# Attention bias as runs of 876 bytes on SyncE's queue, unfolded on VectorE; the first weight tile in two halves

## The chip, the cores and the metric

The kernel runs on one core of one Trainium2 chip. The metric is the device time of one execution in microseconds. A run's time is the median of several executions; the profile is of one execution, taken by the hardware profiler.

## The reference

A two-layer encoder trunk for 256 tokens of width 1024, in float32. Each layer normalises its input, makes queries, keys, values and gates by one projection, runs three attentions, mixes them by sigmoid gates, and adds a feed-forward block: a dense one in the first layer, eight experts of which two are taken in the second. What the change touches is the bias and the mask of the first attention (four heads, a grid of 4 x 64 tokens), and the opening of the first projection:

```python
def neighbourhood_attention(q, k, v, rpb):      # rpb: (heads, 15, 31)
    ...
    c = jnp.arange(GRID_W)                       # 64 columns
    col_start = jnp.clip(c - kw // 2, 0, GRID_W - kw)
    col_mask = (c[None, :] >= col_start[:, None]) & (c[None, :] < col_start[:, None] + kw)
    ...
    dr_idx = key_rows - r[:, None] + NA_WIN_ROWS - 1
    dc_idx = jnp.clip(c[None, :] - c[:, None], -(kw - 1), kw - 1) + NA_WIN_COLS - 1
    bias = rpb.astype(jnp.float32)[:, dr_idx[:, None, :, None], dc_idx[None, :, None, :]]
    sc = jnp.where(col_mask[:, None, :], sc + bias, NEG_INF)

def reference(x, norm_gains, w_in, ...):
    for layer in range(DEPTH):
        h = rms_norm(x, norm_gains[layer, 0])
        proj = h @ w_in[layer]
        ...
```

## The kernel before, in words

Products in the two attention layers and in the dense feed-forward are made from three matmuls each: both operands are split into a high part (a cast to float32r) and a low part (what the cast left over), and `product` issues high x high, high x low and low x high. The weights come as 93 tiles of 128 x 2048 floats (the list `DENSE`; the tiles of `w_branch` are 1536 wide), through a ring of six raw slots (`DENSE_RING`) and three slots for high parts. SyncE issues the loads in the order of the list; from the seventh on each waits until TensorE has used the tile whose slot it takes (`w_used`). ScalarE casts the high part when the tile has landed (`Splitter.dense`, `split_hi`, L508), VectorE subtracts it to get the low part (`split_lo`, L515), and TensorE waits for the low part (`dense_tile`). One projection group of 512 columns takes two tiles, of four chunks of 128 input rows each; for a tile TensorE does 4 chunks x 2 token blocks x 3 matmuls of 512 columns.

The opening of the program is written out by hand on each engine. ScalarE squares the two blocks of x (L840), GpSimd makes the powers (`norm_power`, L724 and L725), VectorE scales x (`norm_apply`, L1068), TensorE transposes it (`norm_transposes`, L1490), ScalarE makes the high part of each transposed chunk (`hT_hi`, L852), VectorE its low part (L1077), and `attention` starts the projection (L1476 to L1478). On ScalarE the cast of tile 0 stands ahead of the eight input chunks, and on VectorE the low part of tile 0 does. Later come ScalarE's squares of the heads (`qkv_out`, L869), VectorE's sums of them (`head_sums`, L1086), GpSimd's powers (`head_power`) and VectorE's rotary steps (`qk_norm_rope`).

The bias is stored reversed in both of its last axes, so that a partition's row is a forward run of the table. GpSimd loads it (`load_bias`, L716) in 16 DMAs a layer, one for each grid row of queries and head: 64 partitions x 4 key rows x 64 floats, runs of 256 bytes. GpSimd then adds the column mask in place (`bias_mask`, L763, 2048 columns), after its first `head_power` in layer 0 and, for layer 1, in the middle of the feed-forward. In layer 0 the loads are issued behind the first `norm_power`. `masked_scores` on VectorE adds the bias to the scores (L1165), one instruction of 2 x 256 columns a head.

## Time and profile before

| | us |
|---|---|
| median of 3 runs | 1497.49 (1496.57 to 1500.15) |
| the profiled execution | 1494.15 |
| its span, first to last instruction | 1492.4 |
| TensorE (PE) busy | 1388.7 |
| VectorE (DVE) busy | 477.2 |
| ScalarE (ACT) busy | 344.8 |
| GpSimd (POOL) busy | 102.5 |

The profile names engines PE, PEld (TensorE's weight loads), DVE, ACT, POOL and SP (SyncE); a "q" behind the name is the engine's instruction queue, where DMAs are issued. L12 is line 12 of the kernel. A row of a timeline gives the start from the span's beginning, the duration, the engine, the line, the operation with its output and inputs by their names in the program, the shapes, and in brackets how long the engine was idle before it and what ended that. Matmuls are pipelined, so their durations overlap. "q1" is the DMA queue that SyncE issues on, "q0" GpSimd's.

### The profile page before, as it was taken

Reading aid. Unit: us, or ns where it says so; the run is one execution under the profiler, and the core shown is the slowest. Engines: PE = TensorE matmul, PEld = TensorE weight load, DVE = VectorE, ACT = ScalarE, POOL = GpSimd, SP = SyncE. Lnnn points to the kernel's source line nnn. Section 1 sums busy time; section 2 is a strip of 40 time slices with the busy share of each in tenths; the row PEclk is TensorE's granted clock in tenths of the full one; section 3 lists DMA queues with packets and bytes.
Section 4 is the critical chain, followed back from the end, with each engine's and each line's share of the span. In section 5 each row is a group of like instructions: output and inputs, shape, how many; then the busy total and the mean of one; then the engine's idle time right before and its main releaser. Section 6 shows DMA issues by size and latency. Waiting matters only on the chain.

```text
span 1492.4 us, 31419 instructions
## 1 busy us (share of the span) xinstructions
PE 1388.7 (93%) x14205; PEld 864.9 (58%) x14205; DVE 477.2 (32%) x697; ACT 344.8 (23%) x502; POOL 102.5 (7%) x128
## 2 busy tenths in 40 slices
PE   6999999999999999799997777999999999999765
PEld 4898889999878889535533113335345345345122
DVE  4775685555468668502000000010020020010021
ACT  4545753333454566200000000000000000000000
POOL 5502000010032000300000000000000000000100
PEclk9999999999999999899999999999999999999998
DMA  9645455655555427799999999999999999999995
GB/s 292 214 148 128 132 193 198 243 201 198 175 165 176 134 93 295 298 362 400 419 417 418 420 418 418 419 417 418 419 418 418 418 418 419 399 418 418 414 417 213
DMA packets 134938, 470.11 MB, mean 315 GB/s; under 512 B 10160, under 2 KB 66384, under 8 KB 106128
## 3 DMA queue, kind: packets, MB, share of 16 engines
q1 hardware_dynamic: 131248, 457.10, 78.6%
q0 software_dynamic: 2176, 6.29, 1.8%
q10 hardware_dynamic: 1376, 4.66, 0.8%
q8 instruction: 113, 1.85, 0.5%
q14 instruction: 25, 0.20, 0.0%
HBM read 462.38 MB, written 9.57 MB: 316 GB/s over the span
## 4 chain that ended last, share of the span: by engine, by line
PE 70%; SPq 17%; DMA 6%; DVE 4%; issue 1%; POOL 1%; ACT 1%; DVEq 0%; ACTq 0%; POOLq 0%
PE bank L1782 22%; PE bank L1804 12%; PE bank L1476 11%; PE bank L1477 10%; PE bank L1478 10%; SPq L616 9%; SPq L621 6%; DMA w_hi<-in_moe_w_down 2%; DMA w_slot<-in_moe_w_gu 1%; DMA w_slot<-in_w_in 1%; DMA w_slot<-in_moe_w_down 1%; SPq L661 1%; PE bank L1512 1%; PE bank L1541 1%; DVE w_slot_lo L515 1%
## 5 line engine op out<-in xcount | busy, mean ns | idle before, releaser
L1782 PE MATMUL bank<-w_slot,a 128*32 128x384 f32 (+1 forms) x4704 | 455.8, 540 | 34.5 <-DMA w_slot<-in_moe_w_gu 33.8
L1782 PEld LDWEIGHTS bank<-w_slot,a 128*32 128x32 f32 x4704 | 151.6, 110 | 333.9 <-issue 249.1
L515 DVE TENSOR_TENSOR w_slot_lo<-w_slot,w_hi_lo 128x2048 fp32r<-128x2048 f32 (+1 forms) x93 | 209.3, 2258 | 108.0 <-ACT w_hi_lo L508 107.2
L508 ACT CAST w_hi_lo<-w_slot 128x2048 fp32r<-128x2048 f32 (+1 forms) x93 | 174.0, 1877 | 126.5 <-PE bank L1478 113.3
L1383 DVE TENSOR_TENSOR a<-a,bank 128x512 f32<-128x512 f32 (+1 forms) x16 | 9.9, 620 | 585.4 <-PE bank L1782 585.4
L1804 PE MATMUL bank<-w_slot,b 128*32 128x256 f32 x2688 | 152.0, 380 | 13.3 <-DMA w_slot<-in_moe_w_down 13.3
L1476 PE MATMUL bank<-w_hi_lo,a_lo 128*128 128x512 f32 x312 | 123.3, 395 | 9.5 <-DVE a_lo L1077 4.7
L1804 PEld LDWEIGHTS bank<-w_slot,b 128*32 128x32 f32 x2688 | 85.6, 110 | 78.0 <-DMA w_slot<-in_moe_w_down 25.6
L1476 PE MATMUL bank<-b_lo,w_hi_lo 128*128 128x256 f32 x448 | 127.0, 283 | 0.8 <-DVE b_lo L1077 0.8
L1477 PE MATMUL bank<-b_lo,w_hi_lo 128*128 128x256 f32 x448 | 126.8, 283 | 0.0
L1478 PE MATMUL bank<-b_lo,w_slot_lo 128*128 128x256 f32 x448 | 126.8, 283 | 0.0
L1477 PE MATMUL bank<-w_slot_lo,a_lo 128*128 128x512 f32 x312 | 122.6, 393 | 0.0
L1478 PE MATMUL bank<-w_hi_lo,a_lo 128*128 128x512 f32 x312 | 122.3, 392 | 0.0
L1476 PE MATMUL bank<-a_lo,w_hi_lo 128*128 128x256 f32 x384 | 112.1, 292 | 1.3 <-DVE w_slot_lo L515 1.3
L1477 PE MATMUL bank<-a_lo,w_hi_lo 128*128 128x256 f32 x384 | 108.5, 283 | 0.0
L1478 PE MATMUL bank<-a_lo,w_slot_lo 128*128 128x256 f32 x384 | 108.4, 282 | 0.0
L1031 ACT ACTIVATE a<-bank 128x512 f32<-128x512 f32 (+1 forms) x16 | 8.7, 544 | 420.2 <-PE bank L1782 420.2
L1476 PEld LDWEIGHTS bank<-b_lo,w_hi_lo 128*128 128x128 f32 x448 | 85.9, 192 | 1.6 <-issue 1.1
L1477 PEld LDWEIGHTS bank<-b_lo,w_hi_lo 128*128 128x128 f32 x448 | 85.9, 192 | 0.5
L1478 PEld LDWEIGHTS bank<-b_lo,w_slot_lo 128*128 128x128 f32 x448 | 85.9, 192 | 0.0
L1804 PE MATMUL bank<-w_slot,a 128*32 128x256 f32 x1344 | 77.6, 384 | 7.8 <-DMA w_slot<-in_moe_w_down 7.6
L1476 PEld LDWEIGHTS bank<-a_lo,w_hi_lo 128*128 128x128 f32 x384 | 73.3, 191 | 11.2 <-issue 8.5
(196 smaller groups left out, 1241.1 us busy)
## 6 DMA issues: line engine op xcount, KB each, us to landing
w_slot<-in_moe_w_gu SPq DMA_DIRECT2D x112, 1024.0 KB, 26.1
w_slot<-in_moe_w_gu SPq DMA_DIRECT2D x112, 768.0 KB, 19.3
w_slot<-in_moe_w_down SPq DMA_DIRECT2D x80, 1024.0 KB, 23.8
w_slot<-in_w_in SPq DMA_DIRECT2D x44, 1024.0 KB, 5.1
w_slot<-in_ffn_w_gu SPq DMA_DIRECT2D x22, 1024.0 KB, 5.0
w_hi<-in_moe_w_gu SPq DMA_DIRECT2D x16, 1024.0 KB, 26.6
w_slot<-in_moe_w_down SPq DMA_DIRECT2D x32, 512.0 KB, 24.0
w_hi<-in_moe_w_down SPq DMA_DIRECT2D x16, 1024.0 KB, 22.7
```

The costliest lines, as they stand in the source:

```text
L508: nc.scalar.copy(hi_slot[n % HI_RING][:, 0:WIDTH[n]], raw[:, 0:WIDTH[n]]).then_inc(hi_ready, 1)
L515: eng.tensor_tensor(lo, raw, hi, ALU.subtract).then_inc(lo_ready, 1)
L616: sp.dma_start(raw_slot[slot][:, 0:width], moe_w_gu[0, e][c * P:(c + 1) * P, col:col + width])\
L621: sp.dma_start(raw_slot[slot][:, 0:n * D_MODEL].rearrange("p (c n) -> p c n", c=n), rows.rearrange("(p c) n -> p c n", p=P)[:, first:first ...
L661: sp.dma_start(rows[:, :, s * Y_STREAM:(s + 1) * Y_STREAM], ys.rearrange("p (b n) -> p b n", b=GROUPS[p])).then_inc(y_stored, 16)
L1476: nc.tensor.matmul(place, lhs[0], rhs[0], start=first, stop=False)
L1477: nc.tensor.matmul(place, lhs[0], rhs[1], start=False, stop=False)
L1478: return nc.tensor.matmul(place, lhs[1], rhs[0], start=False, stop=last)
L1512: last = nc.tensor.matmul(score_bank(d, e)[:, b * SEQ:(b + 1) * SEQ], qkT[rows, qc, b * P:(b + 1) * P], qkT[rows, kc, :], start=True, stop ...
L1541: last = nc.tensor.matmul(pv_bank(v)[rows, 0:SEQ], v_sb[:, kc, vcol:vcol + HEAD], probT_of(v, g, e)[:, kc, :], start=g == 0 and kc == 0, s ...
L1782: last = nc.tensor.matmul(bank[first_bank + b][s * TOKENS:(s + 1) * TOKENS, 0:width], pickedT[:, c, b * TOKENS:(b + 1) * TOKENS], w[:, s * ...
L1804: last = nc.tensor.matmul(y_place(b)[s * TOKENS:(s + 1) * TOKENS, :], actT[part][:, b, first_chunk + n, :], w[:, col:col + Y_STREAM], star ...
```

## The change

The bias of a layer now comes in two DMAs (`load_bias`, on SyncE): for each half of the partitions, 64 partitions x 4 heads x one run of 219 floats (876 bytes), which covers six grid rows at the table's pitch of 31. They go into `spans`, a part of `gate_area` that is not used at that time. In layer 0 they stand in SyncE's queue behind tile 5, in layer 1 ahead of the load of the third feed-forward step's gate tile, behind a wait for the merged attention. VectorE unfolds the runs and adds the mask in one instruction of 1536 columns (`bias_mask`), for layer 0 between the third and the fourth `head_sums`, for layer 1 in step 6 of the feed-forward. `bias` holds six rows for a head instead of two blocks of four, and `masked_scores` issues one instruction for each token block. ScalarE waits for the unfolding before the first gate copy of a layer, which overwrites `spans`. GpSimd loses loads, masks and the waits around them.

Tile 0 is loaded in two DMAs of two chunks each. ScalarE and VectorE split the first half (`first_half`) ahead of the input chunks and the second half behind the first four of them; TensorE waits for the first half's low part, and for the second half's at the third chunk. In every normalisation the transposes of the second token block alternate between chunks 0 to 3 and 4 to 7, so that the pairs that share a bank come together.

```diff
+BIAS_ROWS = 2 * (BLOCKS - 1) + GRID_ROWS
+SPAN = RPB_COLS * (BIAS_ROWS - 1) + GRID_W
...
+        bias = bias_sb[:, :].rearrange("p (h n) -> p h n", h=NA_HEADS)
+        spans = gate_area[:, 0:NA_HEADS * SPAN]
...
+            cols = slice(WIDTH[n] // 2 if begun else 0, WIDTH[n])
+            nc.scalar.copy(hi_slot[n % HI_RING][:, cols], raw[:, cols]).then_inc(hi_ready, 1)
...
+            def first_half(self):
+
+                cols = slice(0, WIDTH[0] // 2)
+                raw, hi, lo = [v[:, cols] for v in (raw_slot[0], hi_slot[0], lo_slot[0])]
+                if self.part == "hi":
+                    self.eng.wait_ge(first_landed, 16)
+                    self.eng.copy(hi, raw).then_inc(first_hi, 1)
+                else:
+                    self.eng.wait_ge(first_hi, 1)
+                    self.eng.tensor_tensor(lo, raw, hi, ALU.subtract).then_inc(first_lo, 1)
+                self.begun = True
...
+                if n == DENSE_RING:
+                    load_bias(0)
+                if tile == ("g", 0, 2):
+                    sp.wait_ge(merged_ready, DC)
+                    load_bias(1)
+                if n == 0:
+                    sp.dma_start(dst[:, 0:2, :], src[:, 0:2, :]).then_inc(first_landed, 16)
+                    src, dst = src[:, 2:4, :], dst[:, 2:4, :]
...
             for layer in range(DEPTH):
...
-                if layer == 0:
-                    load_bias(0)
                 rope_tables(layer)
                 for n in range(HEAD_TILES):
                     head_power(layer, n)
-                    if layer == 0 and n == 0:
-                        bias_mask(0)
...
+                    if k == 0 and c == 4:
+                        split.dense(1)
                     nc.scalar.activation(hT[k % 2][0][:, c, :], bank[4 + c % 4][:, c // 4 * SEQ:(c // 4 + 1) * SEQ],
...
+                act.wait_ge(bias_ready, layer + 1)
                 gate_out(layer, 0)
...
+                shape = [P, NA_HEADS, BIAS_ROWS, GRID_W]
+                windows = bass.AP(spans.tensor, spans.offset,
+                                  [spans.ap[0], [SPAN, NA_HEADS], [RPB_COLS, BIAS_ROWS], [1, GRID_W]])
+                nc.vector.tensor_tensor(bias.rearrange("p h (r c) -> p h r c", c=GRID_W), windows,
+                                        colmask.unsqueeze(1).unsqueeze(1).broadcast_to(shape), ALU.add).then_inc(bias_ready, 1)
...
-                    for c in range(DC):
+                    for i in range(DC):
+                        c = i if b < BLOCKS - 1 else i % 2 * 4 + i // 2
...
+                                if opening and b == 0 and c % 2 == 0:
+                                    pe.wait_ge(lo_ready if c else first_lo, 1)
```

On ScalarE, from the squares of x's second block (`h_sb`) to the casts of tiles 1 to 3 (`w_hi_lo<-w_slot`), with the input chunks (`a_lo<-bank,gainT`) between them, the order before was:

```order
L840 ACTIVATE h_sb,sumsq<-x_sb 128x512 [waits x_block1_loaded]
L840 ACTIVATE h_sb,sumsq<-x_sb 128x512
L508 CAST w_hi_lo<-w_slot 128x2048 [waits slot0_landed]
L852 ACTIVATE a_lo<-bank,gainT 128x256 [waits gainT_ready,xT_done]
L852 ACTIVATE a_lo<-bank,gainT 128x256 [waits xT_done] x3
L852 ACTIVATE a_lo<-bank,gainT 128x256 [waits hT_ready] x4
L508 CAST w_hi_lo<-w_slot 128x2048 [waits slot1_landed]
L508 CAST w_hi_lo<-w_slot 128x2048 [waits slot2_landed]
L508 CAST w_hi_lo<-w_slot 128x2048 [waits w_used,slot3_landed]
```

On ScalarE, over the same stretch, the order is now:

```order
L839 ACTIVATE h_sb,sumsq<-x_sb 128x512 [waits x_block1_loaded]
L839 ACTIVATE h_sb,sumsq<-x_sb 128x512
L545 CAST w_hi_lo<-w_slot 128x1024 [waits first_half_landed]
L853 ACTIVATE a_lo<-bank,gainT 128x256 [waits gainT_ready,xT_done]
L853 ACTIVATE a_lo<-bank,gainT 128x256 [waits xT_done] x3
L513 CAST w_hi_lo<-w_slot 128x1024 [waits slot0_landed,hT_ready]
L853 ACTIVATE a_lo<-bank,gainT 128x256
L853 ACTIVATE a_lo<-bank,gainT 128x256 [waits hT_ready] x3
L513 CAST w_hi_lo<-w_slot 128x2048 [waits slot1_landed]
L513 CAST w_hi_lo<-w_slot 128x2048 [waits slot2_landed]
L513 CAST w_hi_lo<-w_slot 128x2048 [waits w_used,slot3_landed]
```

The cast of tile 0 is two casts of 1024 columns, the first released by its own load, the second moved behind four input chunks.

On VectorE, from the gains to the sums of squares (`head_ss`), the order before was:

```order
L1072 COPY gainT<-bank 128x32 [waits gainT_done]
L515 TENSOR_TENSOR w_slot_lo<-w_slot,w_hi_lo 128x2048 [waits hi_ready,gainT_ready]
L1077 SCALAR_TENSOR_TENSOR a_lo<-bank,gainT,a_lo 128x256 [waits hT_hi_ready] x8
L515 TENSOR_TENSOR w_slot_lo<-w_slot,w_hi_lo 128x2048 [waits hi_ready] x3
L1086 TENSOR_REDUCE head_ss<-soft_area 128x8 [waits square_done] x2
L515 TENSOR_TENSOR w_slot_lo<-w_slot,w_hi_lo 128x2048 [waits hi_ready] x2
L1086 TENSOR_REDUCE head_ss<-soft_area 128x8 [waits square_done] x2
L515 TENSOR_TENSOR w_slot_lo<-w_slot,w_hi_lo 128x2048 [waits hi_ready] x2
L1086 TENSOR_REDUCE head_ss<-soft_area 128x8 [waits square_done] x2
```

On VectorE, over the same stretch, the order is now:

```order
L1077 COPY gainT<-bank 128x32 [waits gainT_done]
L548 TENSOR_TENSOR w_slot_lo<-w_slot,w_hi_lo 128x1024 [waits first_half_hi,gainT_ready]
L1084 SCALAR_TENSOR_TENSOR a_lo<-bank,gainT,a_lo 128x256 [waits hT_hi_ready] x4
L520 TENSOR_TENSOR w_slot_lo<-w_slot,w_hi_lo 128x1024 [waits hi_ready]
L1084 SCALAR_TENSOR_TENSOR a_lo<-bank,gainT,a_lo 128x256 [waits hT_hi_ready] x4
L520 TENSOR_TENSOR w_slot_lo<-w_slot,w_hi_lo 128x2048 [waits hi_ready] x3
L1104 TENSOR_REDUCE head_ss<-soft_area 128x8 [waits square_done] x2
L520 TENSOR_TENSOR w_slot_lo<-w_slot,w_hi_lo 128x2048 [waits hi_ready] x2
L1104 TENSOR_REDUCE head_ss<-soft_area 128x8 [waits square_done]
L1097 TENSOR_TENSOR bias_sb<-gate_area,attn_cst 128x1536 [waits bias_loaded,cst_loaded]
L1104 TENSOR_REDUCE head_ss<-soft_area 128x8 [waits square_done]
L520 TENSOR_TENSOR w_slot_lo<-w_slot,w_hi_lo 128x2048 [waits hi_ready] x2
L1104 TENSOR_REDUCE head_ss<-soft_area 128x8 [waits square_done] x2
```

The low part of tile 0 is parted in the same way, and the unfolding (`bias_sb<-gate_area,attn_cst`) stands between the third and the fourth sum, where it waits for the bias and the constants.

On SyncE, from the first weight tile to the first loads that wait for a slot, the order before was:

```order
L607 DMA w_slot<-in_w_in 128x4x512 x2
L598 DMA qk_gain<-in_qk_gains 128x384
L600 DMA attn_cst<-in_constants 128x1108
L601 DMA cst<-in_constants 128x364
L602 DMA router_sb<-in_moe_router 128x8x8
L607 DMA w_slot<-in_w_in 128x4x512 x4
L607 DMA w_slot<-in_w_in 128x4x512 [waits w_used] x4
```

On SyncE, over the same stretch, the order is now:

```order
L638 DMA w_slot<-in_w_in 128x2x512
L642 DMA w_slot<-in_w_in 128x2x512
L642 DMA w_slot<-in_w_in 128x4x512
L625 DMA qk_gain<-in_qk_gains 128x384
L627 DMA attn_cst<-in_constants 128x1108
L628 DMA cst<-in_constants 128x364
L629 DMA router_sb<-in_moe_router 128x8x8
L642 DMA w_slot<-in_w_in 128x4x512 x4
L614 DMA gate_area<-in_na_rpb 64x4x219 x2
L642 DMA w_slot<-in_w_in 128x4x512 [waits w_used] x4
```

Tile 0 takes two issues, and the two bias loads (`gate_area<-in_na_rpb`) stand behind tile 5, where before none stood on this queue.

## Rows read from the trace of the kernel before

**Rows 1.** the page: span, and TensorE's busy time, share and instructions

```profile
span 1492.4 us, 31419 instructions
...
PE 1388.7 (93%) x14205; PEld 864.9 (58%) x14205; DVE 477.2 (32%) x697; ACT 344.8 (23%) x502; POOL 102.5 (7%) x128
```

**Rows 2.** what TensorE waited for, 0 to 120 us: total, times, longest

```profile
PE bank L1476 <- DVE w_slot_lo L515: 4.1, 2, 3.4
PE bank L1476 <- DVE a_lo L1077: 3.8, 1, 3.8
```

**Rows 3.** the chain of waits in order of time: start, us, what

```profile
5.95 21.82 DMA w_slot<-in_w_in
27.80 1.91 ACT w_hi_lo L508
...
54.17 0.61 ACT soft_area L869
...
408.11 0.70 DVE x_sb L1230
...
411.35 0.78 PE bank L1490 x5
```

**Rows 4.** timeline, 0 to 40 us: start, us, engine, line, operation

```profile
7.59 3.68 PE L1490 MATMUL bank<-cst,h_sb 128*128 128x128 f32 x16 [0.88 <-DVE h_sb L1068]
...
9.61 0.17 DVE L1072 COPY gainT<-bank 128x32 f32<-128x32 f32 x1
10.25 1.90 ACT L508 CAST w_hi_lo<-w_slot 128x2048 fp32r<-128x2048 f32 x1 [3.02 <-DMA w_slot<-in_w_in]
12.06 1.56 ACT L852 ACTIVATE a_lo<-bank,gainT 128x256 fp32r<-128x256 f32 x4
...
14.47 3.22 DVE L1077 SCALAR_TENSOR_TENSOR a_lo<-bank,gainT,a_lo 128x256 fp32r<-128x256 f32 x8
...
15.10 0.76 PE L1476 MATMUL bank<-w_hi_lo,a_lo 128*128 128x512 f32 x1 [3.83 <-DVE a_lo L1077]
...
18.45 2.29 DVE L515 TENSOR_TENSOR w_slot_lo<-w_slot,w_hi_lo 128x2048 fp32r<-128x2048 f32 x1 [0.76 <-ACT w_hi_lo L508]
...
20.30 0.39 PE L1476 MATMUL bank<-w_hi_lo,a_lo 128*128 128x512 f32 x1
...
32.08 0.50 PE L1476 MATMUL bank<-w_hi_lo,a_lo 128*128 128x512 f32 x1 [3.41 <-DVE w_slot_lo L515]
```

**Rows 5.** timeline of SyncE's queue, 8 to 12 us

```profile
5.95 8.66 SPq L607 DMA_DIRECT2D w_slot<-in_w_in  x1
```

**Rows 6.** DMA queues, 8 to 28 us: packets, MB, share of 16 engines

```profile
q1 hardware_dynamic: 3065, 4.15, 69.7%
q0 software_dynamic: 512, 1.05, 35.3%
```

**Rows 7.** GpSimd's DMA queue, 18 to 28 us

```profile
q0 software_dynamic: 267, 0.52, 30.3%
```

**Rows 8.** stretches: busy us by engine, clock, DMA share, GB/s

```profile
0.00:8.30 8.30, 0.98 (x5) 0.89 (x6) 0.89 (x2) 3.95 (x9) 2.11 (x9) 1.00 0.78 263
3.00:4.00 1.00, 0.00 (x0) 0.00 (x0) 0.00 (x0) 0.00 (x0) 0.00 (x0) 1.00 1.00 373
16.00:17.00 1.00, 1.00 (x4) 0.72 (x3) 1.00 (x4) 1.00 (x3) 1.00 (x3) 1.00 1.12 130
28.00:36.00 8.00, 4.59 (x20) 3.48 (x20) 5.77 (x4) 7.33 (x7) 0.12 (x1) 1.00 1.05 387
```

**Rows 9.** VectorE's timeline, 30 to 110 us

```profile
43.92 0.69 DVE L1086 TENSOR_REDUCE head_ss<-soft_area 128x8 f32<-128x512 f32 x1 [1.19 <-ACT soft_area L869]
...
92.45 1.29 DVE L1165 SCALAR_TENSOR_TENSOR soft_area<-bank,attn_cst 128x512 f32<-128x512 f32 x2
93.66 1.41 DVE L1158 SCALAR_TENSOR_TENSOR soft_area<-bank,attn_cst 128x256 f32<-128x256 f32 x4
```

**Rows 10.** one stretch of the first layer's feed-forward

```profile
300.00:400.00 100.00, 100.00 (x714) 94.56 (x713) 51.76 (x36) 37.23 (x24) 4.09 (x1) 1.00 0.58 191
```

More of the change, by code:

```diff
@@ L302, in build @@
         qkT = qkT_area[:, :].rearrange("p (c t) -> p c t", t=SEQ)
-        bias = bias_sb[:, :].rearrange("p (b h k) -> p b h k", b=BLOCKS, h=NA_HEADS)
+        bias = bias_sb[:, :].rearrange("p (h n) -> p h n", h=NA_HEADS)
+        spans = gate_area[:, 0:NA_HEADS * SPAN]
         score_area, prob_area = [soft_area[:, i * 6 * SEQ:(i + 1) * 6 * SEQ] for i in range(2)]
@@ L501, in moe_slot, with split_hi @@
             return slot_order[j % MOE_RING]
-        def split_hi(act, n, landed, raw, free):
+        def split_hi(act, n, landed, raw, free, begun=False):
             act.wait_ge(*landed)
@@ L587, in source, with load_bias @@
                 return rows(ffn_w_gu[layer])[:, :, col:col + FFN_COLS]
+            def load_bias(layer):
+                table = na_rpb[layer, 0:1, 0, 0:1]
+                for half in range(P // GRID_W):
+                    offset = layer * NA_HEADS * RPB_ROWS * RPB_COLS + (NA_WIN_ROWS - GRID_ROWS + half) * RPB_COLS \
+                        + NA_WIN_COLS - GRID_W
+                    src = bass.AP(table.tensor, offset, [[1, GRID_W], [RPB_ROWS * RPB_COLS, NA_HEADS], [1, SPAN]])
+                    dst = spans[half * GRID_W:(half + 1) * GRID_W, :]
+                    sp.dma_start(dst.rearrange("p (h n) -> p h n", h=NA_HEADS), src).then_inc(bias_loaded, 16)
             for b in range(BLOCKS):
@@ L700, in _ @@
             own(nc.gpsimd.memset(neg_half[:, :], -0.5))
-            def load_bias(layer):
-                table = na_rpb[layer, 0:1, 0, 0:1]
-                for b in range(BLOCKS):
-                    for half in range(P // GRID_W):
-                        r = b * (P // GRID_W) + half
-                        for head in range(NA_HEADS):
-                            offset = (layer * NA_HEADS + head) * RPB_ROWS * RPB_COLS \
-                                + (NA_WIN_ROWS - GRID_ROWS + r) * RPB_COLS + NA_WIN_COLS - GRID_W
-                            src = bass.AP(table.tensor, offset,
-                                          [[1, GRID_W], [RPB_COLS, GRID_ROWS], [1, GRID_W]])
-                            dst = bias[half * GRID_W:(half + 1) * GRID_W, b, head, :]
-                            pool.dma_start(dst.rearrange("p (r c) -> p r c", c=GRID_W), src)\
-                                .then_inc(bias_loaded, 16)
             def norm_power(k):
@@ L929, in _ @@
                 norm_squares(2 * layer)
-                split.dense(PLACE[("qkv", layer, 0)] + 1)
+                if layer == 0:
+                    split.first_half()
+                else:
+                    split.dense(PLACE[("qkv", layer, 0)] + 1)
                 hT_hi(2 * layer)
@@ L1073, in norm_apply @@
                     dve.wait_ge(gainT_ready, 1)
-                    split.dense(1)
+                    split.first_half()
                 for c in range(DC):
+                    if k == 0 and c == 4:
+                        split.dense(1)
                     dve.wait_ge(hT_hi_ready, DC * k + c + 1)
@@ L1080, in norm_apply, with bias_mask @@
                     last.then_inc(hT_ready, 1)
+            def bias_mask(layer):
+                if layer == 0:
+                    dve.wait_ge(cst_loaded, 2 * 16)
+                dve.wait_ge(bias_loaded, 16 * 2 * (layer + 1))
+                shape = [P, NA_HEADS, BIAS_ROWS, GRID_W]
[3 more added lines that the diff above has]
+                                        colmask.unsqueeze(1).unsqueeze(1).broadcast_to(shape), ALU.add).then_inc(bias_ready, 1)
             def head_sums(layer, i):
@@ L1162, in masked_scores @@
                         else:
-                            m = band if kind == "C" else bias[:, :, int(UNITS[2 * v + e][3][1]), ::-1]
-                            last = nc.vector.scalar_tensor_tensor(out=dst, in0=src, scalar=SCALE, in1=m,
-                                                                  op0=ALU.mult, op1=ALU.add)
+                            if kind == "C":
+                                last = nc.vector.scalar_tensor_tensor(out=dst, in0=src, scalar=SCALE, in1=band,
+                                                                      op0=ALU.mult, op1=ALU.add)
+                            for b in range(BLOCKS if kind != "C" else 0):
+                                m = bias[:, int(UNITS[2 * v + e][3][1]), 2 * b * GRID_W:2 * b * GRID_W + SEQ][:, ::-1]
+                                last = nc.vector.scalar_tensor_tensor(out=dst[:, b, :], in0=src[:, b, :], scalar=SCALE, in1=m,
+                                                                      op0=ALU.mult, op1=ALU.add)
                         last.then_inc(score_masked, 1)
@@ L1238, in _ @@
                     head_sums(layer, i)
+                    if layer == 0 and i == 2:
+                        bias_mask(0)
                     if i == 5:
@@ L1551, in attention @@
                     for half in range(2):
-                        w = dense_tile("qkv", layer, 2 * n + half, 4)
+                        opening = layer == 0 and n == 0 and half == 0
+                        w = parts(0, 0, 4, WIDTH[0]) if opening else dense_tile("qkv", layer, 2 * n + half, 4)
                         for b in range(BLOCKS):
```

27 lines of the change are left out of this document (8 added, 19 removed).

## The prediction

> **What bounds the kernel now.** I read the page first: TensorE is busy for 93% of a span of 1492.4 us [rows 1]. Such a share is a mean over stages, so the place that the change touches has to be looked at by itself. The list of what TensorE waited for in the first 120 us is short: 3.8 us for the low part of the normalised input, and 4.1 us, 3.4 of it in one piece, for the low part of a weight tile [rows 2]. (Tiles are numbered here in the order of loading; 0 and 1 are the two halves of the first 512 projection columns.) The chain of waits shows where the second piece comes from: it runs 21.8 us through the load of tile 2, which lands at 27.8, then through ScalarE's high part of that tile [rows 3], VectorE's low part, and TensorE's first product with it at 32.08, after 3.41 us of idleness [rows 4]. From there TensorE is the chain until 54.2, where ScalarE's squares and then VectorE take over [rows 3]; they hang on TensorE's results, so what is won before 54 is passed on whole. Behind that I look at the chain once more only at a later normalisation.
>
> The timeline of the opening shows the first piece [rows 4]. ScalarE starts on tile 0 when it has landed, at 10.25, needs 1.90 for the whole tile, and only then takes the transposed input; VectorE's low part of the tile follows, then the input's low part at 14.47, and the first product at 15.10. The transposes were under way from 7.59 for 3.68 us, so TensorE stood still in between.
>
> The queues explain tile 2. Between 8 and 28 us GpSimd's bias loads took 35.3% of the DMA engines' time, 7.1 us, for 1.05 MB, and SyncE's queue 69.7% [rows 6]: together 105%, so they shared the same engines. The rate was 130 GB/s at 16 to 17 us, and 387 from 28 to 36, when the bias was through [rows 8]. SyncE itself was held for 8.66 us in the issue of tile 2 [rows 5].
>
> **The change part by part.** All of it is weighed against the profiled execution, 1494.15 us (its span and 1.75 us around it), which lies 3.34 under the median of 1497.49.
>
> *The opening.* The inputs ahead of tile 0 and tile 0 itself are 2.18 MB; by 8.3 us that many bytes had passed (263 GB/s on the mean [rows 8]), and the tile counted as landed 2.0 us later. The second half's 0.52 MB take 1.4 us of that at 373 GB/s [rows 8], so the first half lands 1.4 us before the whole, at 8.9. At worst it lands with the whole, at 10.25. ScalarE's cast of a half is 1.0 us (half of 1.90 and a little for the start): done by 9.9. VectorE has scaled the input and copied the gains by 9.8; its half of 2.29 takes 1.2 [rows 4], so it is done at 11.1. Meanwhile the transposes of the second block alternate between the two halves of the channels, and the first pair is through at about 10.0 instead of the fifth transpose; ScalarE makes the first four input tiles, 0.39 us each, by 11.8. VectorE's input tiles follow from 11.1 at 0.40 each [rows 4], and as now TensorE starts 0.63 us after the first: at 11.75 instead of 15.10. The second half's cast (11.8 to 12.8) and low part (12.9 to 14.1) are put behind the fourth input tile; TensorE has two products of three matmuls to do before it needs them, at 0.43 us each until 14.3. That just fits.
>
> *Tiles 0 and 1 on TensorE.* The first 12 matmuls now run from 15.10 to 20.30, 0.43 us each, the other 36 to 28.67, at 0.23 each [rows 4]. For 512 columns these are the chip's levels of 1.2 and 2.4 GHz, though the granted clock is given as 1.00 for both. If the opening starts with 12 slow ones again, tile 0 ends at 11.75 + 5.2 + 12 x 0.23 = 19.7. Tile 1's low part is ready at 18.7: the four late input tiles move ScalarE's cast to 14.4 to 16.3, and VectorE needs 2.29 [rows 4]. Tile 1 ends at 25.1.
>
> *Tile 2.* With the bias off GpSimd's queue its 7.1 us of engine time go: the load lands at 20.7. Behind the landing lie 4.3 us today (27.8 to 32.08), so its products can start at 25.0. Both limits meet at 25.1, where it was 32.08: **7.0 us earlier**. Bounds: if only the bias traffic beside tile 2's own packets counts, 30.3% of the ten microseconds from 18 on [rows 7], 3.0 us are won; beyond 7.0 the opening is the limit.
>
> *The split load.* One more issue on SyncE, hidden since the queue has more than it can move. Two 512-KB pieces, the blocks of x, moved at 373 GB/s against 387 for whole tiles [rows 8], so halves cost nothing here. The Trainium skill speaks against them ("DMA: Bandwidth & Descriptors", section Bandwidth: batch to at least 1 MiB for three quarters of the peak); at three quarters of 387 the 1.05 MB would need 0.9 us more, and by an estimate on that page the gain would be 6.1 instead of 7.0.
>
> *The new bias load* stands behind tile 5: two issues and 448 KB, 3.4 us even at the 130 GB/s of the worst stretch [rows 8]. With three more tiles at 2.7 us behind tile 2 it lands at 29 to 33. Queued behind it is tile 6, which TensorE needs at 47 (25.1 + 4 x 5.5). VectorE's unfolding, 1536 columns at the 2.29 us of 2048, is 1.7 us, behind the head sum that ends at 42.7 now and at 35.7 then; there VectorE has 1.19 us idle [rows 9], so the next head sum is 0.6 late, and nobody waits for it: GpSimd's next powers now come only behind its own masking of the bias, which goes. ScalarE's added wait, before the first gate copy, is long met by then. For the second layer the loads stand at the third FFN step, and the unfolding lies in a stretch in which VectorE is busy for 52 of 100 us and TensorE for 100 [rows 10]: nothing.
>
> *The scores.* Two instructions of 512 columns take 1.29 us, four of 256 take 1.41 [rows 9]: 0.06 more per head, eight heads, 0.5 us on VectorE at most, beside a TensorE with gate products to do. I charge nothing.
>
> *Later normalisations.* The alternating transposes are there too. The chain goes through five of them in 0.78 us [rows 3]; with the new order only two stand before ScalarE's first tile, but the second waits for the later half of the input. At most 3 x 0.16 is saved at each of three places, at least nothing; 0.1 each, **0.3 us**, as the wait takes most of it.
>
> Sum: 7.0 + 0.3 = 7.3. The profiled time becomes 1486.9, the median **1490.2 us**. The later expert stage starts its loads on TensorE's and VectorE's signals, so it shifts with them.
>
> **The rivals.**
> *The clock rises sooner.* The transposes now run straight into the products, and if the clock is up by the time the second half of tile 0 is ready, the other 18 matmuls of that tile take 0.23 each. Tile 0 then ends at 14.1 + 4.1 = 18.2, tile 1 goes from 18.8 (its low part) to 24.3: 8.1 us won, median 1489.4. For it: in the trace of before 3.83 us of idleness lay between transposes and products, and they are gone. Against it: the first 12 products were slow although the transposes had run [rows 4]. The Trainium skill ("TensorE: Matmul & The Clock Gate", Part 1) says that the lower clock is the resting state and work on the engine releases it, which favours this case; no run here shows it yet. Chance 0.20.
> *The half comes no earlier than the whole.* Then the cast ends at 11.25, VectorE at 12.5, the first product is at 13.2, and tile 2 starts at 26.6: 5.5 + 0.3 = 5.8 won, 1491.7. For that the lag of 2.0 us between a tile's last bytes and its landing would have to be 3.4 for a half, and nothing in the rows makes it so. Chance 0.10.
> *SyncE's queue, not the bias, holds tile 2.* Its issue blocks for 8.66 us, and the poor rate at 16 to 17 us falls behind it [rows 5, 8]. If that gap stays, only the 3.0 us from 18 on go: 3.3 won, 1494.2, within the bound. Against it: in the gap the bias filled the engines. Chance 0.14.
> *The bias comes too late, and the kernel is slower.* VectorE executes in order: from its wait for the bias it needs 1.7 + 0.7 (head sum) + 2.3 (low part of tile 6) = 4.7 us before TensorE has tile 6. That tile starts at 54.1 today, 47.1 by the forecast. A bias that lands after 42.4 costs, after 49.4 it makes the kernel slower. The longest landing on this queue, 21.8 us [rows 3], counted from an issue at 24, gives 45.8 and is not yet enough; one and a half times that gives 56.7, tile 6 at 61.4, 7.3 us lost, 1504.8. Chance 0.04.
>
> **How the numbers follow.** The forecast has 0.52. About 0.3%, 4.5 us, is what a measurement of this kernel can tell from no change. Forecast, clock and half lie beyond it: faster 0.82. The queue rival is the same: 0.14; slower 0.04. The range goes from the clock rival less 1.4 us of spread between runs to the queue rival: 1488.0 to 1494.5.
>
> **What would show it.** TensorE's first projection matmul near 11.8, tile 2's first near 25, no idle piece of 3 us between; tile 2's landing at 19 to 21; no packets of GpSimd's queue before the expert stage; an unfolding on VectorE of about 1.7 us near 36; the end of the first feed-forward's last residual near 401 instead of 408. The prediction is wrong if tile 2 still lands after 24, if TensorE waits for tile 6, or if the shift at 54 is gone by 408.

## The result, and the profile after

The changed kernel takes **1486.73 us** (median of 5 runs, 1485.88 to 1489.43), beside 1497.49 for the kernel before (5 runs, 1494.62 to 1500.15): ratio 0.9926, interval 0.991 to 0.9942. It is faster, by more than forecast: 1490.2 was said, and the time lies below the range of 1488.0 to 1494.5. The profiled execution took 1486.73 against 1494.15, 7.4 us less, where the forecast from execution to execution was 7.3. That agreement is partly luck, as the points below show.

The page of the changed kernel, its span and busy times [rows 1]:

```profile
span 1484.7 us, 31406 instructions
...
PE 1387.7 (93%) x14205; PEld 863.9 (58%) x14205; DVE 480.3 (32%) x708; ACT 345.2 (23%) x503; POOL 73.8 (5%) x94
```

TensorE has the same instructions; VectorE gained 3 us of work, and GpSimd lost 29.

What TensorE waited for in the changed kernel, 0 to 120 us (total, times, longest) [rows 2]:

```profile
PE bank L1502 <- DVE w_slot_lo L520: 1.9, 3, 1.0
...
PE bank L1502 <- DVE a_lo L1084: 0.2, 1, 0.2
```

The 4.1 us for the weights' low parts are 1.9, and none of it is for tile 2. The 3.8 us for the input's low part are 0.2.

Timeline of the changed kernel: TensorE's opening, with the first matmul of tile 0, of its second half, of tile 1 and of tile 2 [rows 4]:

```profile
7.11 3.65 PE L1517 MATMUL bank<-cst,h_sb 128*128 128x128 f32 x16 [0.91 <-DVE h_sb L1073]
10.96 0.47 PE L1502 MATMUL bank<-w_hi_lo,a_lo 128*128 128x512 f32 x1 [0.20 <-DVE a_lo L1084]
11.26 0.39 PE L1503 MATMUL bank<-w_slot_lo,a_lo 128*128 128x512 f32 x1
11.49 0.40 PE L1504 MATMUL bank<-w_hi_lo,a_lo 128*128 128x512 f32 x1
...
13.56 0.50 PE L1502 MATMUL bank<-w_hi_lo,a_lo 128*128 128x512 f32 x1 [0.98 <-DVE w_slot_lo L520]
...
18.18 0.50 PE L1502 MATMUL bank<-w_hi_lo,a_lo 128*128 128x512 f32 x1 [0.25 <-DVE w_slot_lo L520]
...
23.76 0.39 PE L1502 MATMUL bank<-w_hi_lo,a_lo 128*128 128x512 f32 x1
```

The first product is at 10.96 instead of 15.10, and from the second matmul on they stand 0.23 us apart, not 0.43: the twelve matmuls at the lower clock are gone. Tile 2's products start at 23.76, with no idle time before them, instead of 32.08: 8.32 us won.

Timeline of the changed kernel: ScalarE's casts of the first half and of tile 2, and on VectorE the low part of tile 1 and the unfolding:

```profile
7.41 1.05 ACT L545 CAST w_hi_lo<-w_slot 128x1024 fp32r<-128x1024 f32 x1 [0.62 <-DMA w_slot<-in_w_in]
...
18.55 1.91 ACT L513 CAST w_hi_lo<-w_slot 128x2048 fp32r<-128x2048 f32 x1 [3.04 <-DMA w_slot<-in_w_in]
```

```profile
15.55 2.58 DVE L520 TENSOR_TENSOR w_slot_lo<-w_slot,w_hi_lo 128x2048 fp32r<-128x2048 f32 x1 [0.47 <-ACT w_hi_lo L513]
...
34.20 1.75 DVE L1097 TENSOR_TENSOR bias_sb<-gate_area,attn_cst 128x1536 f32<-128x1536 f32 x1
```

The half landed at 7.41 (the whole tile at 10.25 before), tile 2 at 18.55 (27.80 before). The unfolding takes 1.75 us and has no idle time before it: the bias is there.

DMA queues of the changed kernel, 8 to 28 us [rows 6], and three stretches of it [rows 8] (busy us by engine, clock, DMA share, GB/s):

```profile
q1 hardware_dynamic: 4635, 6.72, 103.5%
```

```profile
3.00:4.00 1.00, 0.00 (x0) 0.00 (x0) 0.00 (x0) 0.00 (x0) 0.00 (x0) 1.00 1.01 393
16.00:17.00 1.00, 1.00 (x6) 0.84 (x5) 1.00 (x1) 0.00 (x0) 1.00 (x1) 1.00 1.05 397
25.00:31.00 6.00, 6.00 (x28) 4.96 (x27) 4.23 (x4) 3.48 (x3) 5.10 (x4) 1.00 1.10 228
```

GpSimd's queue is empty, and SyncE's moves 6.72 MB where it moved 4.15. The issues on it still block: its timeline has [rows 5]

```profile
6.35 9.27 SPq L642 DMA_DIRECT2D w_slot<-in_w_in  x4
```

The rate at 16 to 17 us is 397 GB/s instead of 130. The new bias runs are not free: while they pass, at 25 to 31 us, the engines are just as busy but move only 228 GB/s. TensorE is then on tiles 2 and 3 and waits for none of the tiles behind them: the third of the three waits above comes only at 92.72 us.

What was won at tile 2 is passed on. The last add of the first residual moves from 215.91 to 207.65 (8.26), the second from 408.11 to 399.81 (8.30) [rows 3]; the third from 607.40 to 599.97 (7.43).

### The profile page after: what moved, and what is told of

Read it like the earlier page. It is cut to its first block, busy times and chain, and to the rows that moved or that the text cites. A ratio compares the mean times of both kernels' runs of the same rounds, so it can differ in the third digit from the quotient of the medians.

```text
span 1484.7 us, 31406 instructions
## 1 busy us (share of the span) xinstructions
PE 1387.7 (93%) x14205; PEld 863.9 (58%) x14205; DVE 480.3 (32%) x708; ACT 345.2 (23%) x503; POOL 73.8 (5%) x94
## 4 chain that ended last, share of the span: by engine, by line
PE 69%; SPq 13%; DMA 11%; DVE 4%; issue 1%; ACT 1%; POOL 1%; DVEq 0%; ACTq 0%; POOLq 0%
PE bank L1812 22%; PE bank L1502 11%; PE bank L1834 11%; PE bank L1503 10%; PE bank L1504 10%; SPq L650 7%; SPq L655 6%; DMA w_slot<-in_moe_w_gu 5%; DMA w_hi<-in_moe_w_gu 2%; DMA w_slot<-in_moe_w_down 2%; DMA w_hi<-in_moe_w_down 2%; DVE w_slot_lo L520 1%; PE bank L1539 1%; PE bank L1554 1%; PE bank L1568 1%
## 5 line engine op out<-in xcount | busy, mean ns | idle before, releaser
L520 DVE TENSOR_TENSOR w_slot_lo<-w_slot,w_hi_lo 128x2048 fp32r<-128x2048 f32 (+2 forms) x93 | 207.7, 2240 | 99.2 <-ACT w_hi_lo L513 98.5
L513 ACT CAST w_hi_lo<-w_slot 128x2048 fp32r<-128x2048 f32 (+2 forms) x93 | 173.2, 1868 | 118.3 <-PE bank L1504 114.4
```

What stands on the lines that cost most here:

```text
L513: nc.scalar.copy(hi_slot[n % HI_RING][:, cols], raw[:, cols]).then_inc(hi_ready, 1)
L520: eng.tensor_tensor(lo, raw, hi, ALU.subtract).then_inc(lo_ready, 1)
```

## The experiments

Every ratio is to runs of the kernel before on the same chip, with a 95% interval. Three points of each profile tell most:

| kernel | first product | tile 2's first | first residual's last add | ratio |
|---|---|---|---|---|
| before | 15.10 | 32.08 | 215.91 | |
| before again (e3) | 15.06 | 31.04 | 214.81 | 1.0003 (0.9988 to 1.0017) |
| changed | 10.96 | 23.76 | 207.65 | 0.9926 (0.991 to 0.9942) |
| changed again (e4) | 11.65 | 23.89 | 207.72 | 0.994 (0.9921 to 0.9959) |
| changed, third (e11) | 11.10 | 23.68 | 207.55 | 0.9931 (0.9905 to 0.9957) |
| e1 bias alone | 15.04 | 28.04 | 211.85 | 0.997 (0.9957 to 0.9983) |
| e2 halves alone | 11.32 | 30.06 | 215.74 | 0.9992 (0.9978 to 1.0005) |
| e5 bias first | 11.56 | 26.00 | 211.61 | 0.9965 (0.9953 to 0.9977) |
| e6 late on GpSimd | 11.16 | 23.66 | 214.53 | 0.9972 (0.996 to 0.9984) |
| e7 filler | 14.54 | 25.83 | 209.74 | 0.9954 (0.9936 to 0.9971) |
| e8 plain order | 11.66 | 24.33 | 208.19 | 0.9945 (0.9927 to 0.9962) |

### The two parts, each alone

e1 is the changed kernel without the halves and without the new order of transposes:

```diff
-                if n == 0:
-                    sp.dma_start(dst[:, 0:2, :], src[:, 0:2, :]).then_inc(first_landed, 16)
-                    src, dst = src[:, 2:4, :], dst[:, 2:4, :]
...
-                    split.first_half()
+                    split.dense(1)
...
-                        c = i if b < BLOCKS - 1 else i % 2 * 4 + i // 2
+                        c = i
```

> Only the bias is changed (SyncE's queue, unfolding on VectorE); tile 0 is whole and the transposes are in their old order. Theory of the two limits: the opening and tile 2 are two limits one behind the other, and the later one decides. TensorE then starts at about 15.1 as before, runs 12 slow matmuls, goes through tiles 0 and 1 without a stop, and begins tile 2 at about 28.7 instead of 32.1: 3.4 us won by the profile, a ratio near 0.9975. Rival, the parts add up: tile 2 lands 9 us earlier and so the bias alone gives more than half of the 8.4 us that the whole change wins by 54 us.

e2 is the kernel before with the halves, their waits and the order of transposes, and with the bias on GpSimd's queue as it was.

> Only the opening is changed (tile 0 in halves, alternating transposes); the bias stays on GpSimd's queue in runs of 256 bytes. Theory of the two limits: the first product starts near 11, tiles 0 and 1 end near 23.7, and TensorE then waits for tile 2, which lands at 27 to 28 as before, until 31.5 to 32: nothing or up to 0.5 us won. Rival, the parts add up: 4 us won, as the first product comes 4 us earlier.

With the bias alone (1489.94 us, 12 runs) tile 2 landed at 19.02, TensorE never waited for it, and the first residual was done at 211.85: 4.1 us before the profiled execution of the kernel before, 3.0 before its second one, where the theory had 3.4. With the halves alone (1494.84 us, 12 runs) it was done at 215.74, and nothing was won. TensorE began 3.8 us earlier and then waited for the same transfer. Timeline of the halves alone, TensorE around that wait:

```profile
23.66 0.39 PE L1501 MATMUL bank<-w_hi_lo,a_lo 128*128 128x512 f32 x1
30.06 0.80 PE L1499 MATMUL bank<-w_hi_lo,a_lo 128*128 128x512 f32 x1 [6.00 <-DVE w_slot_lo L517]
30.65 0.63 PE L1500 MATMUL bank<-w_slot_lo,a_lo 128*128 128x512 f32 x1
31.07 0.63 PE L1501 MATMUL bank<-w_hi_lo,a_lo 128*128 128x512 f32 x1
```

The idle 3.4 us became 6.0, and behind them the matmuls are 0.43 us apart again. The products of tile 2 began 2.0 us earlier than in the kernel before, earlier than the 31.5 to 32 expected, and that lower clock (granted 0.50 from 30 to 34 us) gave nearly all of it back. So there are two limits in series, the start of TensorE and the landing of tile 2. Each part lifts one, and the halves are worth something only with the bias out of the way. By the means of the runs the bias alone wins 4.9 us and the halves alone 0.7, of 9.0 for both. The 4.9 are no less than the half that the rival of e1 asked for (4.2), so e1 alone does not refute a plain sum; that the two parts together win more than 4.9 and 0.7 does.

### Both kernels again

> The kernel before, once more, to see where its executions differ. The profiled execution of before took 1494.15, the timed ones up to 1500.15. Theory of the draw: the opening repeats (tile 2 begins within 1 us of 32.1, the end of the first residual of the feed-forward within 1 us of 408) and what differs lies in the expert stage, behind 615 us. Rival: the opening of the profiled execution was a lucky one, and tile 2 begins later than 33 in this execution, so that the change wins more than 8.4 us in most executions.

> The changed kernel once more, for a second profile and five more times. Theory of the draw: the first product at 11.0 to 11.6, tile 2 begins at 23.5 to 24.5, the shift at the end of the feed-forward 8.0 to 8.5 us against the profile of before; the time between 1484 and 1490. Rival: the first product moves by 1 us or more between executions because the loads land at other times.

> The changed kernel again, beside the two fillers on the same chip. Theory (8.3 to 8.6 us are won, as the opening shows): ratio 0.993 to 0.995. Rival (the recorded comparison, 0.9926, is the right one and the other calls drew low): ratio 0.991 to 0.9926.

The kernel before gave 1496.12, the changed one 1486.76 and 1486.03. Together, the 91 runs of the kernel before have a median of 1495.4 and a mean of 1495.6 (1490.3 to 1504.3), the 17 of the changed kernel 1486.4 and 1486.6 (1484.8 to 1489.4). The means differ by 9.0 us, plus or minus 0.8 from the spread of the runs. The three runs from which the forecast was counted, 1497.49, were a draw 2 us high.

Two of these expectations hold in part. In e3 the opening came about as expected, but what differs from the first profile lies between the first and the third residual (395.4 us against 391.5) and not in the expert stage behind them, which took 883.3 us against 885.0. In e4 the first product and tile 2 came as expected, but at the second residual the kernel was 7.4 us ahead (400.74), not 8.0 to 8.5; in e11 it was 7.8 (400.34). The ratio of e11, 0.9931, lies in its theory's range, but its interval does not exclude the rival's.

### The place of the bias on the queue (e5)

```diff
-                if n == DENSE_RING:
+                if n == 2:
                     load_bias(0)
```

> The changed kernel, with the two bias loads of 876-byte runs put on SyncE ahead of weight tile 2 in place of behind tile 5. Theory (what stands ahead of tile 2 on its way sets its landing): in the changed kernel the two loads hold the 16 DMA engines for some 2 to 5 us (the transfer rate falls to 171-226 GB/s for about that long at 25-30 us), so tile 2's cast starts at 21 to 23.5 us instead of 18.55-19.2, TensorE waits 1.5 to 4 us for tile 2's low part, tile 2's products start at 25.3 to 27.8 us instead of 23.65, and 1.5 to 4 us of the 8.6 us by the medians are lost: ratio 0.9952 to 0.997. Rival (only the 256-byte runs, or GpSimd's queue, hold tile 2; the place costs nothing because SyncE's issues are taken long before the data): tile 2's cast starts within 1 us of 19, no wait at tile 2, ratio 0.994.

The theory held: 1489.22 us, tile 2 cast at 21.70 instead of 18.33 to 19.18, TensorE idle for 2.05 us, and the first residual 4.0 us later than in the changed kernel. Timeline of this kernel, TensorE at tile 2, and its stretches around it:

```profile
26.00 0.50 PE L1502 MATMUL bank<-w_hi_lo,a_lo 128*128 128x512 f32 x1 [2.05 <-DVE w_slot_lo L520]
26.34 0.39 PE L1503 MATMUL bank<-w_slot_lo,a_lo 128*128 128x512 f32 x1
26.57 0.58 PE L1504 MATMUL bank<-w_hi_lo,a_lo 128*128 128x512 f32 x1
26.95 0.63 PE L1502 MATMUL bank<-w_hi_lo,a_lo 128*128 128x512 f32 x1
```

```profile
22.00:25.00 3.00, 1.95 (x9) 1.30 (x7) 1.34 (x1) 2.21 (x2) 0.56 (x2) 1.00 1.06 388
25.00:28.00 3.00, 2.00 (x6) 1.62 (x7) 2.60 (x2) 3.00 (x5) 0.00 (x0) 0.77 1.05 384
```

The products start 2.2 us late (26.00 against 23.78, the mean of the three profiles of the changed kernel). Behind the pause the granted clock falls to 0.77 and eight matmuls run at 0.43 us: 8 x 0.2 = 1.6 more. The price of a late tile is the wait and then the clock.

### Only the moment, or also the engine? (e6)

The halves of e2, with the bias on GpSimd as before but later in its program:

```diff
-                if layer == 0:
-                    load_bias(0)
                 rope_tables(layer)
                 for n in range(HEAD_TILES):
                     head_power(layer, n)
-                    if layer == 0 and n == 0:
-                        bias_mask(0)
+                    if layer == 0 and n == 1:
+                        load_bias(0)
+                if layer == 0:
+                    bias_mask(0)
```

> The halves of tile 0 with the products' new order, but the bias stays as it was in the kernel before: 256-byte runs through GpSimd's queue, mask on GpSimd; only its place in GpSimd's program is later (issued behind the second head's square sums, masked behind the fourth). Theory (only the moment of the bias' transfer costs, not its run length or its engine): tile 2's cast starts at 18.5 to 20 us, no wait for tile 2 on TensorE, its products at about 24, ratio 0.993 to 0.996, like the changed kernel (0.994). Rival (the unfolding by VectorE and the long runs are worth something of their own): the opening is won, but the transfer and the mask of 5.5 us on GpSimd then stand in the way of the head sums and of the tiles that land at 30 to 50 us, and 2 to 6 us are lost again before the first score: ratio 0.996 to 0.9985.

The opening is won whole (tile 2 at 23.66), and 6.9 us are lost behind it: 1491.74 us, a ratio in the rival's range, but not for the rival's reason. Timeline of this kernel, 68 to 86 us:

```profile
68.39 4.61 POOL L779 TENSOR_TENSOR bias_sb<-bias_sb,attn_cst 128x2048 f32<-128x2048 f32 x1
68.45 5.37 DVE L1147 TENSOR_TENSOR gate_area<-gate_area,head_rstd 128x768 f32<-128x768 f32 x1 [1.53 <-POOL head_rstd L749]
...
76.97 0.96 DVE L1147 TENSOR_TENSOR gate_area<-gate_area,head_rstd 128x768 f32<-128x768 f32 x1
...
82.78 2.79 PE L1625 MATMUL bank<-cst,gate_area 128*128 128x128 f32 x12 [4.77 <-ACT qkT_area L964]
85.23 0.56 PE L1499 MATMUL bank<-a_lo,w_hi_lo 128*128 128x256 f32 x1
85.59 0.41 PE L1500 MATMUL bank<-a_lo,w_hi_lo 128*128 128x256 f32 x1
85.80 0.41 PE L1501 MATMUL bank<-a_lo,w_slot_lo 128*128 128x256 f32 x1
```

VectorE's product starts 0.06 us after GpSimd's mask and takes 5.37 us; the same instruction takes 0.96 once the mask is over. So TensorE waits 4.77 us for the queries, and its next transposes and matmuls run slowly at a granted clock of 0.50 (82 to 86 us), the matmuls 0.21 us apart where they are 0.12 from 89 us on. Of the 6.9 us, 4.4 are VectorE's (5.37 less 0.96), the rest the clock's: the twelve transposes take 2.79 us, 1.54 in the changed kernel, and sixteen matmuls lose 0.09 each. The Trainium skill ("SBUF — State Buffer", section Who interferes with whom) says that a VectorE instruction with two inputs in SBUF and a GpSimd instruction that reads SBUF exclude each other, and that the later one waits for the whole of the other; this trace agrees, with 5.37 against 0.96. So taking the mask off GpSimd is a part of the change with a worth of its own: it lets the bias come late without that collision. Until that product this kernel is level with the changed one (68.45 us against 68.55), so up to there neither the 256-byte runs nor GpSimd's queue cost anything, once they come late. What the long runs are worth by themselves, and whether the mask has a place on GpSimd without a collision (before the change it ran at 41.12 us), no run shows.

### The clock at the first products (e7)

e1, the bias alone, with 18 transposes between the first norm's transposes and the first product:

```diff
+                if k == 0:
+                    for i in range(18):
+                        nc.tensor.transpose(bank[1][:, i % 4 * P:(i % 4 + 1) * P], h[:, 0, i % 8 * P:(i % 8 + 1) * P], ident)
```

> The bias part alone (tile 0 whole, plain order of transposes), plus 18 transposes that nobody reads, into a bank that the first products overwrite, put between the first norm's transposes and the first product: they fill the pause of TensorE there and do nothing else. Theory (the pause ahead of the first product lets the granted clock fall, and work on TensorE through it keeps it up; this is what the halves won beside the earlier start): first product at 15.0 to 15.4 us as without filler, but from the second on 0.23 us apart instead of 0.43 for the first 12, so tile 2's products start at 26 to 26.6 us instead of 28.6, 2.0 to 2.6 us earlier than with the bias alone; ratio 0.995 to 0.9958 where the bias alone gave 0.997. Rival (the products run at 0.43 us for another reason, as the first use of the weight tile or the transfers beside it): the first 12 are 0.43 apart again, tile 2 at 28.6, ratio 0.997.

Timeline of the bias alone, TensorE (first fence), and with the filler (second):

```profile
7.68 3.68 PE L1506 MATMUL bank<-cst,h_sb 128*128 128x128 f32 x16 [1.10 <-DVE h_sb L1065]
15.04 0.77 PE L1492 MATMUL bank<-w_hi_lo,a_lo 128*128 128x512 f32 x1 [3.68 <-DVE a_lo L1074]
15.60 0.63 PE L1493 MATMUL bank<-w_slot_lo,a_lo 128*128 128x512 f32 x1
16.03 0.63 PE L1494 MATMUL bank<-w_hi_lo,a_lo 128*128 128x512 f32 x1
```

```profile
7.30 3.68 PE L1506 MATMUL bank<-cst,h_sb 128*128 128x128 f32 x16 [0.85 <-DVE h_sb L1065]
10.77 2.41 PE L1512 MATMUL bank<-cst,h_sb 128*128 128x128 f32 x18
14.54 0.47 PE L1492 MATMUL bank<-w_hi_lo,a_lo 128*128 128x512 f32 x1 [1.36 <-DVE a_lo L1074]
14.85 0.40 PE L1493 MATMUL bank<-w_slot_lo,a_lo 128*128 128x512 f32 x1
15.09 0.40 PE L1494 MATMUL bank<-w_hi_lo,a_lo 128*128 128x512 f32 x1
```

Work that does nothing but fill the pause brings the products to 0.23 us apart. From the first product to tile 2 the time falls from 13.00 to 11.29 us. The other 0.5 us of its lead come from tile 0, which happened to land at 9.70 instead of 10.20. The sixteen transposes run slowly in both, 0.23 us each, and the 18 fillers at 0.13: the clock rises behind the sixteen, and a pause before the products gives it back. This is what the halves won besides the earlier start. The Trainium skill's rule ("TensorE: Matmul & The Clock Gate", Part 1), that rest means the lower clock and work releases it, which the prediction set beside its rival with the clock, is borne out here: 0.43 us apart behind the pause, 0.23 with work in it.

### The order of the transposes (e8)

```diff
-                    for i in range(DC):
-                        c = i if b < BLOCKS - 1 else i % 2 * 4 + i // 2
+                    for c in range(DC):
```

> The changed kernel with the plain order of the eight transposes of the last token block (0 to 7) in place of the alternating one, so that the cast of the first half's operand waits for the fifth transpose's group, not the second's. Theory (the alternating order only helps the later normalisations, by 0.1 us each, and the opening by less than 0.5, since the first product waits for the weight's low part and not for the transposes): first product within 0.5 us of 11.0-11.65, later normalisations (from the residual's last add to the first product) 5.0 to 5.4 us as in both kernels, ratio 0.994 to 0.9947. Rival (the order is needed for the early start): first product 0.8 us or more later and the ratio 0.9945 to 0.9955.

The theory held but for one number: the first product at 11.66, at the edge of the three of the changed kernel (10.96 to 11.65), and 1487.50 us. From the last add of a residual to the first product the plain order takes 5.01, 5.73 and 5.00 us, the alternating one 4.97, 5.28 and 4.96 in the changed kernel's profile. The 5.73 lies outside the 5.0 to 5.4 expected; its eight transposes took 1.95 us in place of 1.09, so this execution was at the lower clock there.

### Pauses filled at the later normalisations (e9, e10, e12)

```diff
+            def filler(n, at=0):
+                for i in range(n):
+                    nc.tensor.transpose(bank[at][:, SEQ + i % 2 * P:SEQ + (i % 2 + 1) * P], ident, ident)
...
+                if k:
+                    pe.wait_ge(x_ready, 4 * (k - 1) + 1)
+                    filler(8)
                 for b in range(BLOCKS):
+                    if k and b:
+                        filler(6)
...
+                if k:
+                    filler(3, int(k == 0))
```

> The changed kernel plus transposes that nobody reads (8 ahead of the first token block's transposes, 6 between the two blocks, 3 behind them) in TensorE's pauses at the three later normalisations; nothing else. Theory (what differs from one execution of a kernel to the next, 2 to 5 us, is the granted clock after these pauses: eight transposes took 1.09, 1.38 or 1.97-2.15 us there, and the products behind them are 0.43 or 0.23 us apart): with the pauses filled the transposes take 1.1 us and the products 0.23 each time, the two stretches between residuals' last adds are at most 192.2 and 199.3 us in every execution, the runs lie closer together than the 2.8 to 3.6 us of the changed kernel, and the median is 1 to 3 us lower than the changed kernel's in this call. Rival (the spread comes from elsewhere, or the fillers push the transposes back because they run past the wait they should fill): median within 0.5 us of the changed kernel, or up to 1 us above it.

> As the one before, and also at the first normalisation: 5 transposes that nobody reads ahead of the gain's transpose and 3 behind the sixteen. Theory (work on TensorE ahead of 7.4 us lets the clock rise before the sixteen transposes, which took 3.65-3.75 us at the lower clock in every run so far): the sixteen take under 3 us or end with the normalised second block at 9.0 plus 1.1, and the first product starts 0.2 to 0.6 us earlier and none of the first 24 products is 0.43 us apart; median 0.2 to 0.8 us below the one before. Rival (the first product waits for other engines): the first product within 0.2 us of 11.0-11.65, same median.

> The changed kernel with the filled pauses at the three later normalisations again, for a second sample. Theory (the filled pauses are worth about 1 us): median 1484.5 to 1485.9, below the 1486.0, 1486.7 and 1486.8 of the changed kernel's three samples. Rival (the 1.0 us was the draw): median 1486.0 or more.

Of the theory of e9 half fell. In it no product behind the three later normalisations was slow, and the stretches between the residuals were 192.17 and 199.37 us in its profile; the median was 1485.03, 1.0 below the changed kernel beside it. But the runs lay further apart (4.1 us), not closer, and the transposes of the second block took 1.38 us, not 1.1. That 1.38 is the alternating order at the higher clock, which I had taken for a slow clock: with the plain order the eight take 1.09 [rows 3 has five of them in 0.78]. The second sample, e12, gave 1486.00, on the rival's line. Over both samples the mean is 1485.3 (12 runs) against 1486.6 (17 runs), which is 1.3 us with an uncertainty of about 1.0; as they were not all taken side by side, that is a hint and not a result. e10 fell in all but one point (none of its first 24 products was 0.43 us apart): the identity matrix landed at 7.53, the five transposes ahead of the gains' had to wait for it, the sixteen started at 9.03 and still took 3.67, and the first product came at 12.82; 1485.93 us.

## Why the prediction was right and where it was wrong

**Right: the mechanism.** Two limits that meet, both lifted. GpSimd's traffic, not the block on SyncE's queue, held tile 2 (SyncE still stands 9.27 us in the issues of tiles 2 to 5, yet tile 2 lands at 18.55). Lifting one alone gave 4.9 and 0.7 us of the 9.0, as e1 and e2 show. The rival of SyncE's queue, 3.3 us won, is out; so are the half that comes no earlier and the bias that comes too late.

**The step that failed is in "Tiles 0 and 1 on TensorE": that the opening starts at the lower clock again, with tile 0 ending at 19.7** and tile 1 at 25.1. The forecast took twelve matmuls at 0.43 us over from the trace of before, where a pause of 3.83 us stood ahead of them, into an opening without that pause. In the three profiles of the changed kernel none, four and three are slow, and tile 2's products start at 23.68 to 23.89: 1.2 to 1.4 us earlier than forecast, a gain of 8.3 in the profile instead of 7.0. The rival with the clock, which had 0.20, is what happened, and e7 shows its cause. All profiles fit it: 9 to 12 slow products where the pause stands ahead of them (before, e3, e1), none to six in the rest, where it is gone or filled. Once they are so few, their number no longer counts: tile 1 starts at 18.11 to 18.32 in all three, 0.05 us behind the end of its own low part, which the prediction had at 18.7. So some 0.5 of the 1.2 to 1.4 us is that low part being ready earlier, and fewer slow products would have won nothing more. The other steps were near. The half landed at 7.4 to 8.7 (forecast 8.9), its low part took 1.22 us (1.2), the first product was at 10.96 to 11.65 (11.75), tile 2 landed at 18.33 to 19.18 (20.7), so that its low part was ready 0.4 to 1.0 us ahead of its first product.

**The second error, and the larger one: the base.** In "The change part by part" I set the profiled execution 3.34 us under the median of three runs and carried that over. Of 91 runs the median is 1495.4, so the profiled execution lies 1.3 under it. From 1495.4 the same gain would have given 1488.1, just inside the range; the mended start of tile 2 alone, 1488.9; both, 1486.8, where 1486.73 was measured. That fit is better than the numbers deserve: the second profile of the kernel before has tile 2 at 31.04, so the opening won 7.8 us by the means of the profiles and 8.3 by the first one.

**Why execution to execution agreed all the same: luck.** Between the first residual and the third the profiled execution of the kernel before needed 391.5 us, and the changed one 392.3, which gave 0.8 of the 8.3 back. The chain of the changed kernel there:

```profile
403.05 2.15 PE bank L1517 x8
405.20 0.66 PE bank L1502
405.86 0.43 PE bank L1503
```

Eight transposes at 2.15 instead of 1.38 and the next products 0.43 apart: the lower clock after a pause of TensorE, in some executions and not in others. Before the change the profile [rows 3] had caught an execution without it. Other profiles of kernels with the plain order needed 395.4 (e3), 395.4 (e1), 396.4 (e7) and 394.2 us (e8) for that stretch.

**The later normalisations** were charged 0.1 us each. At the higher clock the alternating order gains 0.04 at the first (4.97 against 5.01) and at the second (5.14 in e4 against 5.18). What it may do beyond that is open: six profiles with it need 391.4 to 393.9 us for the stretch above (mean 392.5), five with the plain order 391.5 to 396.4 (mean 394.6). If real, those 2 us would account for the 1.3 us between the 7.7 won at the first residual (means of the profiles of both kernels) and the 9.0 between the means of the runs. e8, 1487.5 us, points that way, but by less than the runs scatter. It is not settled.

**Costs set at nothing.** The unfolding (1.75 us; 1.7 forecast) delays nobody. The split scores take 1.42 us a pair of heads in place of 1.29; the chain of each layer holds one such pair, at 112.58 and 504.90 us, so 0.13 us at most in each. The halves' two 512-KB pieces cost nothing: tile 2 landed at 18.33 to 19.18 with them and at 19.02 without (e1). The batching rule of the Trainium skill ("DMA: Bandwidth & Descriptors", section Bandwidth) rests on DMAs issued from GpSimd; had it applied here, tile 2 would have come later. Pieces behind one another on a busy queue do not show it.

## What to carry to other kernels

Look for limits in series: a part that lifts only the first (the halves alone) looks worthless until the second goes, and the gain of both is read at the point where they meet. Put bulk that is not needed yet behind what the critical engine waits for, and count it by its own rate: runs of a few hundred bytes pull the queue down while they pass, on whatever queue they stand. A pause of TensorE costs itself and then slow products, so do not carry the lower clock over from a trace once the pause is gone; and take the base from many runs, not from three.

## What was not expected of the hardware

The granted clock does not follow a pause in a fixed way: behind the 3.41 us of idleness at tile 2 [rows 4] the matmuls of the kernel before were 0.23 us apart from the second on; behind 2.05 us in e5 two matmuls ran at the higher clock and the next eight at the lower. The column of the granted clock said 1.00 while the first products ran at 0.43 us, but 0.77 in e5. While the 876-byte runs passed, the queue moved 228 GB/s on the mean of 25 to 31 us, where whole tiles move at 397. That is no faster than with the 256-byte runs, 231 on the mean of 10 to 25 us: what became shorter is the transfer, 0.45 MB in place of 1.05, and not its rate. And the pairs of transposes that share a bank took 1.38 us for eight, where the plain order takes 1.09 at the same clock; no run here tells why.
